# The final norm's squares in f32, added on GpSimd and VectorE ahead of a single statistics matmul

## The edit

For the tiles 1 to 7 the final norm's eight squares are written in f32, four into the buffer of y1 and four into that of mx. A new stage "fsum" stands after up unit 1: GpSimd adds the first four, VectorE the last four, and VectorE then adds the two sums into one bf16 block (in mx). The statistic is one matmul on that block, and it stands after up unit 2 where it stood after up unit 1; the scaling of the second half and the four stores also come one unit later. The last tile's final norm stays as it was.

```diff
--- before.py
+++ after.py
@@ -131,10 +131,11 @@
         else:
             n3 = norm_order("g3", ti - 1)
             put(0, n3[0])
-            put(1, n3[1], n3[2])
-            put(2, n3[3])
+            put(1, ("fsum", ti - 1))
+            put(2, n3[1], n3[2])
+            put(3, n3[3])
             for i in range(4):
-                put(3 + i, ("store", ti - 1, (2 * i, 2 * i + 1)))
+                put(4 + i, ("store", ti - 1, (2 * i, 2 * i + 1)))
             if far <= NT:
                 for i, stage in enumerate(load_x(far)):
                     put(7 + i, stage)
@@ -332,6 +333,8 @@
         a_sq = sem("a_sq")
         a_rstd = sem("a_rstd")
         d_y = sem("d_y")
+        d_fsum = sem("d_fsum")
+        p_fsum = sem("p_fsum")
         d_sums = sem("d_sums")
         a_gv = sem("a_gv")
         d_bn = sem("d_bn")
@@ -405,6 +408,10 @@
         vln_h = g[:, 12:13, :]
         a_h = g[:, 13, :].rearrange("p (t c) -> p t c", c=4)
         yc1 = g[:, 14:22, :]
+
+        y1_f, mx_f = (v[:].rearrange("p (c a) t -> p c (a t)", c=4).bitcast(F32) for v in (y1, mx))
+        fsq = [y1_f[:, k, :] for k in range(4)] + [mx_f[:, k, :] for k in range(4)]
+        fsum = mx[:, 2, :]
         squares = [acc[i][j][:] for i in range(NSET) for j in range(2)] + [bbuf[0][:], bbuf[1][:]]
         cc1 = (vt[:, 0, :], acc[0][1][:], acc[1][0][:], small[:])
         cu_h = acc[1][1][:].rearrange("p (c t) -> p c t", c=4)
@@ -443,6 +450,8 @@
 
             if summed(which, ti):
                 return squares[k]
+            if which == "g3" and ti < NT:
+                return fsq[k]
             if ti == 0:
                 return mx_h[:, k, :] if which == "g1" else y1_h[:, k, 0:2]
             return sq2[:, k, :] if (which, ti) == ("g1", 2) else mx[:, k, :]
@@ -512,6 +521,8 @@
                         pe.wait_ge(d_const, 2)
                     if summed(which, ti):
                         group(stage, [(onesm[:], y[:, 0, :])], bank(stage)[:, :], [(d_sums, 7 * sums_no[which, ti] + 7)])
+                    elif which == "g3" and ti < NT:
+                        group(stage, [(onesm[:], fsum)], bank(stage)[:, :], [(d_fsum, 4 * ti)])
                     else:
                         group(stage, [(onesm[:], sq_of(which, ti, k)) for k in range(KD)], bank(stage)[:, 0:T],
                               [(a_sq, m * KD + k + 1) for k in range(KD)])
@@ -882,6 +893,17 @@
                     dve.wait_ge(d_hconv, 4)
                     dve.tensor_copy(out=yc_h[:, 0:4, :], in_=cc_h)
                     dve.tensor_tensor(out=yc_h[:, 4:8, :], in0=cc_h, in1=cc_h, op=ALU.mult).then_inc(d_hconv, 1)
+                elif kind == "fsum":
+                    ti = stage[1]
+                    m, no = norm_no["g3", ti], 4 * (ti - 1)
+                    for k in range(5, 8):
+                        dve.wait_ge(a_sq, m * KD + k + 1)
+                        if k > 5:
+                            dve.wait_ge(d_fsum, no + k - 5)
+                        dve.tensor_tensor(out=fsq[4], in0=fsq[4], in1=fsq[k], op=ALU.add).then_inc(d_fsum, 1)
+                    dve.wait_ge(p_fsum, 3 * ti)
+                    dve.wait_ge(d_fsum, no + 3)
+                    dve.tensor_tensor(out=fsum, in0=fsq[0], in1=fsq[4], op=ALU.add).then_inc(d_fsum, 1)
                 elif kind == "lna":
                     ti = stage[1]
                     T = late_len(ti)
@@ -979,6 +1001,14 @@
                         if jj == NFC - 1:
                             gate_mul(ti, jj)
 
+                elif kind == "fsum":
+                    ti = stage[1]
+                    m = norm_no["g3", ti]
+                    for k in range(1, 4):
+                        pool.wait_ge(a_sq, m * KD + k + 1)
+                        if k > 1:
+                            pool.wait_ge(p_fsum, 3 * (ti - 1) + k - 1)
+                        pool.tensor_tensor(out=fsq[0], in0=fsq[0], in1=fsq[k], op=ALU.add).then_inc(p_fsum, 1)
                 elif kind == "edge":
                     _, ti, grp = stage
                     f0, f1 = EDGES[grp]
```

## The computation

```python
def rms_norm(x, g):
    xf = x.astype(jnp.float32)
    r = lax.rsqrt(jnp.mean(xf * xf, axis=-1, keepdims=True) + NORM_EPS)
    return (xf * r).astype(x.dtype) * g

def reference(...):                       # x: (4, 8192, 1024) f32
    h = x
    y = rms_norm(h, mix_norm_g)           # first norm
    ...                                   # conv group and gMLP group, side by side
    h = h + mixed @ w_out
    y2 = rms_norm(h, ffn_norm_g)          # second norm
    up = causal_dwconv(y2 @ w_up)         # 1024 -> 5632, width 3
    gate, val = up[..., :2816], up[..., 2816:]
    h = h + (jax.nn.silu(gate) * val) @ w_down
    return rms_norm(h, final_norm_g)      # final norm: the one that is changed
```

## The kernel as it stood

| | |
|---|---|
| time, median of 3 runs | 1473.31 us (1472.54 to 1480.5) |
| time of the profiled execution | 1476.25 us |
| its span on the slowest core | 1474.4 us (cores: 1462.6 to 1474.4) |
| TensorE matmuls, busy | 1409.7 us (96%), 7773 matmuls |
| VectorE, busy | 901.4 us (61%) |
| ScalarE, busy | 853.0 us (58%) |
| GpSimd, busy | 503.5 us (34%) |
| share of the chain that ended last: TensorE / DMA / ScalarE / VectorE / GpSimd | 70% / 8% / 7% / 5% / 2% |

### One profiled run, no edit

One profiled execution on the slowest core, in us unless ns is written; L12 is line 12 of the kernel. 1 busy time (PEld: TensorE's weight loads), 2 busy tenths in 40 slices (PEclk: granted clock), 3 DMA queues, 4 the chain that ended last, 5 costly groups with the idle time before them and its releaser, 6 DMA issues.

```text
span 1474.4 us, 25506 instructions; the slowest of 8 cores (1462.6 to 1474.4 us)
## 1 busy us (share of the span) xinstructions
PE 1409.7 (96%) x7773; PEld 633.7 (43%) x7773; DVE 901.4 (61%) x1684; ACT 853.0 (58%) x1359; POOL 503.5 (34%) x559
## 2 busy tenths in 40 slices
PE   5889898999989999999999999999999999999996
PEld 2434443444434444444444444444444444444443
DVE  2755564636965368654777459663787538754852
ACT  3454666417774187733886267851886347844852
POOL 0001463202751037400563027410384016531760
PEclk9999999999999999999999999999999999999998
DMA  9997994669879966447554577447654386344642
GB/s 185 222 250 169 217 206 131 139 154 243 223 205 215 246 217 212 145 156 208 182 172 151 167 200 215 158 141 174 203 186 165 136 232 172 126 146 171 193 144 79
DMA packets 59843, 267.39 MB, mean 181 GB/s; under 512 B 6976, under 2 KB 19520, under 8 KB 35392
## 3 DMA queue, kind: packets, MB, share of 16 engines
q1 hardware_dynamic: 54816, 231.17, 50.2%
q0 software_dynamic: 4896, 34.61, 14.1%
HBM read 242.29 MB, written 40.37 MB: 192 GB/s over the span
## 4 chain that ended last, share of the span: by engine, by line
PE 70%; DMA 8%; ACT 7%; issue 5%; DVE 5%; SPq 2%; POOL 2%; ACTq 0%; DVEq 0%; POOLq 0%
PE ps L485 45%; PE ps L616 21%; DMA ring<-w_all 4%; PE ps L556 4%; DMA scr<-ring 2%; DVE xb L802 2%; SPq L1061 2%; DMA ring<-scr 1%; ACT mx L653 1%; POOL g L951 1%; ACT bb L741 1%; DVE acc L925 1%; DVE vln L838 1%; ACT acc L739 1%; ACT L665 1%
## 5 line engine op out<-in xcount | busy, mean ns | idle before, releaser
L485 PE MATMUL ps<-y,ring 128*128 128x512 bf16 x3584 | 799.3, 382 | 20.4 <-DMA ring<-w_all 6.1
L485 PEld LDWEIGHTS ps<-y,ring 128*128 128x128 bf16 x3584 | 348.1, 98 | 448.6 <-issue 46.1
L976 POOL TENSOR_TENSOR acc<-acc,bb 128x510 f32<-128x510 f32 x176 | 223.6, 1271 | 554.2 <-DVE acc L925 553.2
L616 PE MATMUL ps<-g,ring 128*128 128x512 bf16 x1408 | 313.4, 382 | 4.4 <-POOL g L951 4.4
L951 POOL TENSOR_TENSOR g<-acc 128x510 bf16<-128x510 f32 x176 | 225.3, 1282 | 7.4 <-ACT acc L630 7.1
L616 PEld LDWEIGHTS ps<-g,ring 128*128 128x128 bf16 x1408 | 138.4, 98 | 173.0 <-issue 8.8
L739 ACT ACTIVATE acc<-ps,vecs_s 128x510 f32<-128x510 f32 x176 | 136.5, 776 | 49.1 <-PE ps L485 32.3
L932 DVE SCALAR_TENSOR_TENSOR acc<-ps,vecs_s,acc 128x510 f32<-128x510 f32 x176 | 131.7, 749 | 19.7 <-DVE acc L929 1.8
L744 ACT ACTIVATE acc<-ps,vecs_s 128x510 f32<-128x510 f32 x176 | 137.2, 780 | 7.7 <-PE ps L485 7.7
L630 ACT ACTIVATE acc<-acc 128x510 f32<-128x510 f32 x176 | 111.5, 633 | 51.3 <-POOL acc L976 51.1
L941 DVE TENSOR_TENSOR xb<-xb,ps 128x512 f32<-128x512 f32 x64 | 44.0, 688 | 153.6 <-PE ps L616 153.6
(11 more groups left out here) (130 smaller groups left out, 1084.6 us busy)
## 6 DMA issues: line engine op xcount, KB each, us to landing
ring<-scr SPq DMA_DIRECT2D x138, 1024.0 KB, 6.7
ring<-w_all POOLq DMA_DIRECT2D x30, 1024.0 KB, 13.5
scr<-ring SPq DMA_DIRECT2D x21, 1024.0 KB, 11.3
ash<-a SPq DMA_DIRECT2D x128, 135.0 KB, 6.8
xb<-xs SPq DMA_DIRECT2D x33, 512.0 KB, 7.2
outT<-xb SPq DMA_DIRECT2D x64, 256.0 KB, 8.6
ring<-scr SPq DMA_DIRECT2D x12, 768.0 KB, 5.3
ring<-w_all POOLq DMA_DIRECT2D x4, 768.0 KB, 9.3
```

Source lines behind the costliest of these rows:

```text
L485: mm = pe.matmul(out, lhsT, rhs, start=(i == 0), stop=(i == len(pairs) - 1))
L616: mm = pe.matmul(psb[b][:, :], rv[:, c, i * 128:(i + 1) * 128], g[:, f0 + c, :], start=f0 + c == 0, stop=f0 + c == NFC - 1)
L976: pool.tensor_tensor(out=ag[:, 2:TT], in0=ag[:, 2:TT], in1=bbuf[jj % 2][:, 2:TT], op=ALU.add).then_inc(p_add, 1)
```

## Expected

TensorE was taken to bound the steady tiles. A net 3.8 us per tile, plus about 1 us for VectorE's backlog, made 27 to 34 us over seven tiles: forecast 1503 us, range 1484 to 1514 us.

## Timing with the edit

Slower: a run takes 3.0% more time than it did.

The changed kernel took 1520.81 us in the median, against 1473.3 us before. The ratio is 1.0303, with a 95% interval of 1.0285 to 1.0321, so it is slower by about 44.6 us.

A forecast was written before the change was run, and what follows sets the result against it.

The forecast's parts named there:

- VectorE's backlog: VectorE reaches its next up units and the final scaling, one unit later, with more backlog; about 1 us more per tile.
- Slower, through TensorE waiting at the statistic: After up unit 2, TensorE waits at the new statistic for the adds; chance 0.85 of slower by over 0.5%.
- Seven matmuls less at each of seven statistics: One of eight statistics matmuls stays; each changed statistic gives back 1.5 us on the critical path, 10.6 us in all.
- about 5.3 us at the statistic: TensorE leaves up unit 2 at about 540.65 and waits for VectorE's last add, made near 546 us.
- the price of the adds: After up unit 1, GpSimd's three adds at 1.26 us plus handovers end near 545.1; VectorE's three at 0.69 us by 542.5.
- +3.8 us per tile: Net loss at each changed statistic: about 5.3 us of TensorE's wait against 1.5 us of saved matmuls.
- The other side: Adds finish inside up unit 2, TensorE waits for nothing: 1462.7 us; chance of faster by over 0.5%: 0.06.

## Looking back

### Why the prediction was wrong

The forecast was 1503 us, at most 1514; 1520.81 us were measured. The measured outcome has one main cause: the adds that replace the matmuls take time in the in-order streams of VectorE and GpSimd, in a stretch where TensorE needs the banks of PSUM that VectorE reads out, and TensorE loses more by them than the 10.6 us of saved matmuls. In the changed kernel this shows as TensorE waiting for the sum seven times, 45.3 us in all, with about 17 us of half-clock matmuls behind the waits. Two things show that it is the adds. With all seven on VectorE, instead of three on GpSimd and four on VectorE, the sum came 1.5 us sooner after up unit 1, the waits fell to 34.6 us, the time from 1520.81 to 1506.17 us, and the cores' median span from 1510.6 to 1501.0 us. And with the statistic one unit later still, nothing waited for the sum, yet the kernel took 2.2% more than the kernel before with the adds on both engines and 1.4% more with all on VectorE, with about 30 us of waits for banks; the kernel before, with its statistic moved just as far and no adds, waited 6.2 us for such banks and took 1.0002 times its time.

That the change loses time, and by a wait at the statistic, was forecast rightly. Two steps of the forecast's sum failed: it has no term for TensorE's clock behind the wait (16.9 us measured), and it prices the adds as if each engine ran alone (waits of 45.3 us in all, not 37.1). A third term, up to 7 us for VectorE's backlog, erred the other way (4.0 us less were measured), so it is the clock that carries the time beyond the range: with the waits as measured and no term for the clock, the sum gives 30.7 us, or 1504 us.

Point by point:

- Slower, through TensorE waiting at the statistic for a chain over GpSimd and VectorE: right. The trace of the changed kernel shows the wait where it was forecast, and what ends it is VectorE's last add.
- Seven matmuls less at each of seven statistics, 10.6 us: right; TensorE ran 49 matmuls less.
- The wait, "about 5.3 us at the statistic": mis-sized, 6.4 to 6.7 us. The step that failed is the price of the adds: three on GpSimd at 1.26 us each and three on VectorE at 0.69 us each, as if each ran alone. Run together they took 5.1 us on either engine. With VectorE's three left out, GpSimd's took 4.1 us in six of the seven tiles and the wait was 5.4 us. That is 7 to 8 us of the time.
- A net of "+3.8 us per tile" from the wait: the sum lacked the clock. The prediction let TensorE go on at full speed after the wait. The granted clock fell from 1.00 to 0.50 while it waited, and up unit 3 took about 9.1 us instead of 6.9: 2.4 us per tile with the statistic, about 17 us in all. This is the largest term that was missing. With the wait filled with 28 matmuls that nobody reads, the clock stayed at 1.00, the unit took 7.0 us and the kernel 1510.75 us, inside the range; but it gained only 7.7 of the 17 us: TensorE then met late banks (4.5 us), and 3 to 5 us were not traced. The Trainium skill ("TensorE: Matmul & The Clock Gate", Part 1) names these two levels, 2.4 GHz for a busy and 1.2 GHz for an idle TensorE; the trace agrees.
- "About 1 us more per tile" for VectorE's backlog: wrong for the changed kernel. TensorE's waits for the banks of the up units fell from 4.3 to 0.3 us; most of that is the later place, for in the kernel before, moved one unit without adds, they fell to 0.5 us. The backlog was there all the same: where the wait for the sum was taken away, by setting the statistic another unit later, it came out as about 30 us of bank waits.
- The other side, 1462.7 us if the adds finished in time: with the statistic one unit later than in the change they did, and the kernel still took 1495 us at best.

The sum as it should have been: 45.3 + 16.9 - 10.6 - 4.0 = 47.6 us, where the forecast had 27 to 34 us, and 44.6 us were measured.

### What to carry to other kernels

Before work is moved from a busy TensorE to engines that feed it, ask when the result is there, in the order of each engine's stream, and not how much idle time they have in all: VectorE was busy 61% and GpSimd 34% of the span, and neither could give the result in the 6.9 us of an up unit. Price two engines that will read SBUF together from rows in which they do so. To a wait of TensorE of some microseconds add the matmuls that run at the lower clock behind it, and where a wait is removed, look for the next one (here PSUM banks) before counting the gain.

### What the runs showed of the hardware

- An f32 add of 128x512 with both inputs in SBUF took 0.685 us on VectorE with GpSimd idle and 1.568 us (medians) beside GpSimd's adds; GpSimd's went from 1.27 to as much as 1.72 us. Seven adds on VectorE took 5.5 us, the first two of them beside a product of GpSimd's; with three on GpSimd and four on VectorE the sum took 7.1 us.
- The granted clock fell from 1.00 to 0.50 in all 21 tiles (seven each of three versions, one core each) in which TensorE stood idle for 4.9 to 6.7 us at the statistic, in one of them just behind the wait. It also fell behind a bank wait of 2.4 us that followed shorter ones, in three of the four tiles of one core that had it (16 matmuls in 5.2 us; in the fourth it stayed at 1.00 and they took 3.5). It stayed at 1.00 where 28 matmuls filled the wait.
- GpSimd's second add, which needs the first, began 0.43 us after the first one's end in one tile of seven, in the changed kernel and with VectorE's adds left out; in the other tiles the profile shows no idle time there.
